# A two-layer transformer on eight cores: who makes the first tile's cosine products, and when angles, sines and one norm are done

**Profile.** One profiled execution on the slowest core, in us unless ns is written; L12 is line 12 of the kernel. 1 busy time (PEld: TensorE's weight loads), 2 busy tenths in 40 slices (PEclk: granted clock), 3 DMA queues, 4 the chain that ended last, 5 costly groups with the idle time before them and its releaser, 6 DMA issues.

```text
span 3950.6 us, 62132 instructions; the slowest of 8 cores (3934.6 to 3950.6 us)
## 1 busy us (share of the span) xinstructions
PE 3534.0 (89%) x20336; PEld 1653.5 (42%) x20336; DVE 1873.8 (47%) x3719; ACT 1850.6 (47%) x2730; POOL 217.4 (6%) x256
## 2 busy tenths in 40 slices
PE   5599799897999979899899988999899997989979
PEld 2334344343444434444344444444344443444434
DVE  4555454553536533355453654556354563434442
ACT  4453543545535456544533544354554545554341
POOL 2401200000000000000100010000100001000000
PEclk9599999998999999999999999999899999999989
DMA  9289967431235312254235332353223431114414
GB/s 197 59 201 204 213 125 186 153 119 54 86 102 172 133 49 70 71 170 139 80 108 171 132 119 70 107 177 132 69 79 104 168 134 55 69 66 149 135 59 149
DMA packets 161517, 477.41 MB, mean 121 GB/s; under 512 B 17176, under 2 KB 17432, under 8 KB 161208
## 3 DMA queue, kind: packets, MB, share of 16 engines
q1 hardware_dynamic: 143560, 424.96, 32.1%
q0 software_dynamic: 17648, 48.47, 8.2%
HBM read 455.90 MB, written 65.93 MB: 132 GB/s over the span
## 4 chain that ended last, share of the span: by engine, by line
PE 70%; DVE 8%; DMA 7%; ACT 7%; issue 6%; SPq 1%; DVEq 0%; POOL 0%; ACTq 0%; POOLq 0%
PE ps L840 25%; PE ps L852 14%; PE ps L743 7%; PE ps L828 6%; PE ps L806 5%; PE ps L780 4%; ACT PT L971 3%; DMA wscr<-V 2%; PE ps L764 2%; PE ps L869 2%; DMA wscr<-ring 2%; DMA wscr<-KT 2%; PE ps L864 1%; ACT rstd L913 1%; PE ps L756 1%
## 5 line engine op out<-in xcount | busy, mean ns | idle before, releaser
L840 PE MATMUL ps<-hF,ring 128*128 128x512 bf16 x4976 | 1206.0, 382 | 22.5 <-DVE hF L1041 15.2
L971 ACT ACTIVATE PT<-ps 128x1024 bf16<-128x1024 f32 (+1 forms) x764 | 698.7, 915 | 678.7 <-PE ps L782 485.1
L840 PEld LDWEIGHTS ps<-hF,ring 128*128 128x128 bf16 x4976 | 459.7, 98 | 558.3 <-issue 94.2
L852 PE MATMUL ps<-arena,ring 128*128 128x512 bf16 x2585 | 589.0, 381 | 15.0 <-DVE xT L1077 12.6
L806 PE MATMUL ps<-V,PT 128*128 128x129 bf16 x4352 | 367.7, 226 | 18.7 <-DVE PT L1099 9.9
L852 PEld LDWEIGHTS ps<-arena,ring 128*128 128x128 bf16 x2585 | 249.4, 98 | 313.8 <-issue 27.9
L806 PEld LDWEIGHTS ps<-V,PT 128*128 128x128 bf16 x4352 | 287.8, 101 | 153.3 <-issue 78.1
L780 PE MATMUL ps<-q,KT 64*128 64x512 bf16 (+3 forms) x640 | 230.8, 361 | 108.3 <-ACT PT L971 107.8
L1095 DVE TENSOR_TENSOR arena<-ps,sg 128x512 bf16<-128x512 f32 x352 | 243.5, 692 | 113.0 <-PE ps L840 83.5
L1051 DVE SCALAR_TENSOR_TENSOR qnb<-ps,prm,rstd 128x512 bf16<-128x512 f32 x208 | 155.9, 749 | 280.6 <-ACT rstd L915 280.3
L939 ACT ACTIVATE sqb<-xT 128x512 bf16<-128x512 f32 x256 | 153.6, 622 | 247.5 <-DVE xT L1073 154.6
(11 more groups left out here) (145 smaller groups left out, 3945.5 us busy)
## 6 DMA issues: line engine op xcount, KB each, us to landing
ring<-wscr SPq DMA_DIRECT2D x461, 512.0 KB, 3.5
ring<-wscr SPq DMA_DIRECT2D x217, 352.0 KB, 3.5
xT<-x SPq DMA_DIRECT2D x64, 256.0 KB, 6.6
out<-xT SPq DMA_DIRECT2D x64, 256.0 KB, 4.6
ring<-w POOLq DMA_DIRECT2D x29, 512.0 KB, 13.5
wscr<-ring SPq DMA_DIRECT2D x29, 512.0 KB, 10.7
KT<-w POOLq DMA_DIRECT2D x22, 512.0 KB, 16.5
wscr<-KT SPq DMA_DIRECT2D x22, 512.0 KB, 12.7
```

The lines of the kernel that those rows point to most:

```text
L840: last = eng.matmul(bank(p.bank[grp]), lhsT=slab(it, kc * 256 + colo, 128), rhs=hF[:, kc, :], start=(kc == 0), stop=(kc == 7))
L852: last = eng.matmul(bank(p.bank[grp]), lhsT=slab(it, (kc % 11) * 128, 128), rhs=arena[:, kc, :], start=(kc == 0), stop=(kc == NHC - 1))
L971: eng.activation(out=PT[slot["pt", it]][:].rearrange("p (c n) -> p c n", c=2)[:, :, 0:N], in_=ps[:, b * 512:(b + 2) * 512].rearrange("p (c ...
```

**Old kernel.**

| what | value |
|---|---|
| time, median of 3 (lowest, highest) | 3958.59 us (3956.53, 3986.97) |
| the profiled execution: its time, the span of its slowest core | 3952.15 us, 3950.6 us |
| spans of the 8 cores | 3934.6 to 3950.6 us |
| busy share of the span: PE, DVE, ACT, POOL | 89%, 47%, 47%, 6% |

**Reference program.**

```python
def rope_tables(positions):
    inv = 1.0 / (ROPE_THETA ** (jnp.arange(0, HEAD_DIM, 2, dtype=jnp.float32) / HEAD_DIM))
    ang = positions.astype(jnp.float32)[..., None] * inv
    return jnp.cos(ang), jnp.sin(ang)

def apply_rope(x, cos, sin):
    ...
    return jnp.concatenate([x1 * c - x2 * s, x2 * c + x1 * s], axis=-1).astype(x.dtype)

def reference(x, positions, ...):
    cos, sin = rope_tables(positions)
    for l in range(DEPTH):                      # DEPTH = 2
        h = rms_norm(x, attn_norm[l])
        if l < N_A:                             # layer 0: causal attention over 2048 tokens
            x = x + diff_attention(h, cos, sin, ...)
        else:                                   # layer 1: window of 128, shared keys and values
            kw, vw = shared_kv(x, cos, sin, kv_norm, w_kv, k_norm)
            x = x + swa_sink_attention(h, cos, sin, ..., kw, vw)
        x = x + swiglu(rms_norm(x, ffn_norm[l]), w_gate_up[l], w_down[l])
    return x
```

**Patch.**

- The cosine products of tile 0 in layer 0 (16 jobs) go from POOL to DVE. POOL keeps those of layer 1. The items at which POOL issues the casting loads stay where they were.
- Both groups of angles are reduced one after the other by POOL; the sine of group 1 and the load of tile 1's tables go from the middle of tile 0's attention to its end, and the sine of group 2 goes behind the feed-forward norm of tile 0.
- Group 2's four working buffers are in `xT[1]` instead of `hF`, so POOL no longer waits for the stores of group 1 (`trig_kept[1]`), and the loads of tile 1's input wait for the stores of group 2 (`trig_kept[2]`).
- In step 1, layer 0's gate stream runs 40 entries instead of 20 before the input norm of tile 2 (the third such norm) begins.

```diff
@@ make_plan, start of step s == 0 @@
         if s == 0:
             p.put("lam", 0)
-            more = []
+            for g in range(1, (NT + 6) // 4):
+                attn[36 * g:36 * g] = [(0.01, lambda g=g: p.put("angle", g))]
             if NT > 1:
-                p.put("angle", 1)
-                more += [lambda: p.put("sine", 1), lambda: p.put("trig", 1)]
-            if NT > 5:
-                more.append(lambda: p.put("angle", 2))
-                attn.append((0.01, lambda: p.put("sine", 2)))
-            attn[36:36] = [(0.01, thing) for thing in more]
+                attn += [(0.01, lambda: p.put("sine", 1)), (0.01, lambda: p.put("trig", 1))]
@@ make_plan, after the feed-forward norm of layer 0 @@
         nf(A, "f0")
+        if s == 0 and NT > 5:
+            p.put("sine", 2)
         run(rest[8:])
...
-            split = 20
+            split = 40 if s == 1 else 20
             run(only(main[:split]))
@@ build_program, angle_room @@
+        if g == 2:
+            return xT[1][:, i, :]
         return hF[:, 2 * i:2 * i + 2, :].rearrange("p a b -> p (a b)").bitcast(F32)
@@ build_program @@
-    on_pool = {it for it in p.items if it[0] == "rot" and (it[2] == 1 or it[1] == 0)}
+    on_pool = {it for it in p.items if it[0] == "rot" and it[2] == 1}
@@ vector_program, nx @@
                 if w == "f0":
 
+                    if NT > 1:
+                        q.wait_ge(trig_kept[1], 32 * len(group_tiles(1)))
                     for g in range(1, (NT + 6) // 4):
-                        q.wait_ge(trig_kept[g], 32 * len(group_tiles(g)))
+                        q.wait_ge(trig_turn[g], 2)
@@ angles @@
         q.wait_ge(pos_in[g], 16 * len(group_tiles(g)))
-        if g == 2:
-            q.wait_ge(trig_kept[1], 32 * len(group_tiles(1)))
@@ sync_program, xin @@
                 if t >= 2:
                     q.wait_ge(x_out[t % 2][c], 16 * (t // 2))
+                elif t == 1 and NT > 5:
+                    q.wait_ge(trig_kept[2], 32 * len(group_tiles(2)))
```

**Effect.** About level: a run takes 0.3% less time than it did.

The change makes the kernel a little faster: 3953.02 us against 3963.34 us before (medians of 20 runs each), a ratio of 0.997 with a 95% interval of 0.9959 to 0.9982, which is 12 us (7 to 16). Executions in which one half of the chip ran at a lower clock are left out of every ratio; they are in the medians.

What follows compares the result with a forecast made beforehand. PE was taken to bound the kernel, with the change acting on its waits. From 3958.6 us, 7 us (kept of 14 at the start) and 10 us (step 1) were subtracted: 3941.6, say 3942 us, range 3926 to 3962.

Steps and rivals of the forecast that it cites:

- The wait of 11.43 us goes, and DVE takes the product in time that it spent waiting: Start: with cosine products on DVE, PE's 11.43 us wait goes; DVE adds about 0.7 us a job in waiting time.
- 3 us from the sine of the first group of angles: First attention: table loads and sine hold ACT from 140.28 to 145.2 us; moved to its end, counted as 3 us gained.
- The sine of the second group (tiles 5 to 7) costs nothing: Before the first gate: ACT has 6.47 us idle and the sine needs about 3.7, so no cost.
- the strongest way to a slower kernel: SP stands before group 2's sines until about 210 us; first weight pass ends 20 us later, 3968 us with step 1's gain.
- tile 1's input starting no earlier: Loads of tile 1's input, now behind the sines of group 2, start no earlier than before; no separate size given.
- one discount: PE reaches the first gates some 14 us earlier, but not all stays; the forecast keeps 7 us.
- 7 of 14 us are lost to DMA engines that are 87% busy or more: From 200 to 450 us: busy DMA engines and waits through casting loads and stores; 7 of the 14 us kept.
- PE waits longer for POOL's queue at 415 us: At 415 us PE already waits 6.19 us for POOL's queue of loads; an early PE waits longer there.
- 20 more gate entries ahead of tile 2's norm give 10 us: Step 1: PE's 14.65 us wait for squares of tile 2's input is covered; counted as 10 us.
- the discount on weight loads: Step 1: weight loads behind tile 2's input in SP's queue come due sooner, so 10 us counted of the 14.65 us wait.

**Why the forecast was right in its range, and where its steps missed.**

The main cause of the gain is that tile 0's cosine products left POOL's queue. With that edit alone the kernel took 0.9972 of the time before (0.9956 to 0.9989), and with the whole change but these products back on POOL it took 1.0004 (0.9994 to 1.0015). POOL stood in front of a casting load (a weight slab's first read, cast to bf16) until a store had freed the slot, the product was queued behind it, and PE waited 11.43 us for what came of it. On DVE the wait is gone, although POOL now stands there for 16.63 us.

Point by point:

- *The wait of 11.43 us goes, and DVE takes the product in time that it spent waiting.* Right. The product takes 0.69 us on DVE, and PE's wait before the ninth rotary job is 0.83 us. The first output projection came 13.9 us earlier with this edit alone. That is more than the wait, a term that the forecast didn't have: behind the wait the granted clock was 0.50, and the seven jobs that follow took 26.2 us before and 23.6 after.
- *3 us from the sine of the first group of angles (tiles 1 to 4) leaving the middle of the attention.* Right for PE: with the products on DVE the first output projection came another 2.8 to 3.9 us earlier. But it reaches nothing else. SP then has eight small stores and two table loads ahead of the first slab store, where it had six stores before, and the slab that PE waits for later comes no earlier.
- *The sine of the second group (tiles 5 to 7) costs nothing.* This is the step that failed worst. It was looked at on ACT, where it is indeed nearly free (ACT is still idle for 4.06 us before the first gate). On SP, which issues in order, it holds tile 1's input until 208.57 us, with 19 us between the stores before and the input behind. The harm is in what stands behind the input: the next slab store was issued 1.2 us later than in the kernel before, where the one ahead of the hold had been 16.4 us earlier. POOL's casting loads wait for such stores, and from there on they had a lead of about 8 us over the kernel before, against 12 to 14 in the three kernels that had the cosine products on DVE and no hold. With this sine moved back to the end of the attention the down projection ended 3.6 us earlier, and with the cosine products on DVE alone 4.2 us earlier, which is little more than the 3.2 us between two executions of one kernel. Over the whole execution the cost shows where the products stayed on POOL: with the longer split and the moved sines the kernel took 2.1 us more than the one before, with the longer split alone 4.3 us less (means over the cores, standard errors 1.1 and 1.4). The forecast named this hold as the strongest way to a slower kernel, at 20 us. In the sum it stands only as tile 1's input starting no earlier, one of two reasons for one discount, and the stores behind it are left out there. It is real, and about 4 us in size at the end of the down projection. The Trainium skill, "DMA: Bandwidth & Descriptors", section "Two DMAs through the same engine are not ordered", says that one has to wait for the first transfer's completion semaphore before the dependent one is issued. SP's timeline has this wait: six stores issued by 202.6 us, the last of them landed at 208.50, and the input issued at 208.57.
- *7 of 14 us are lost to DMA engines that are 87% busy or more, and to the chain of casting loads and stores.* The size was nearly right by luck: 16.9 us gained in the start and 8.1 left at the end of the down projection. The chain is what carries the loss (POOL stood 17.83 us for a store before the load that PE waited for), but busy DMA engines are not its cause. The cosine products alone, with the same busy DMA engines, kept 12.3 of 13.9 us, and the 1.6 us lost are within what two executions of one kernel show. A busy phase moves forward with the transfers that begin it. What it doesn't follow is a PE that is early while its transfers are not.
- *PE waits longer for POOL's queue at 415 us.* Not seen. The two rotary jobs there waited 4.5 us together before and 4.4 us after (means of six cores). The longer wait came earlier, at the casting load of the down projection: 12.6 us instead of 3.5 (medians).
- *20 more gate entries ahead of tile 2's norm give 10 us.* Too much by double: the stretch from tile 1's first output projection to its last down projection became 4.5 us shorter in the whole change, 5.5 and 5.6 us with the split alone, and 3.8 us where the split was added to the cosine products. The wait before tile 2's norm fell by 10 us as forecast, but 5.15 us of new waits came up, mostly among the rotary jobs of tile 2, which have 20 gate entries fewer to hide behind. The forecast had put the discount on weight loads.

The sum was 17 us (3942 us) and 12 us were measured. The range, 3926 to 3962 us, held the 3953.02 us.

Two things stay open. That the change without its sine part is faster in time than the whole change isn't shown (0.9965 and 0.997, each well inside the other's interval). And behind tile 1's pass through layer 0 the four kernels with the cosine products on DVE needed 3098.6 to 3100.6 us on average, and the four executions without 3094.4 to 3096.7 us, though the work is the same there. Single cores spread over 10 us and more in each, but the two groups don't overlap; what gives back these 2 to 6 us isn't known.

**What to carry to other kernels.**

An engine's queue that issues DMAs which wait for slots is a bad place for compute on which PE depends: what counted here was less how long the product takes there (1.17 us against 0.69) than what stood before it (13.15 us). When work is moved, follow it on every in-order queue that it passes, the one that issues its stores above all; a gap on the computing engine says nothing about them. And a stream that is started later beside the same partner is covered less at its other end.

**What the runs showed of the hardware that was not expected.**

A phase in which the DMA engines are busy for 87% or more of the time over some 200 us was taken for a fixed end time. It wasn't: with the cosine products on DVE alone a casting load near its start was issued 14.0 us earlier (232.1 us before), and the one that PE waits for in the down projection 13.5 us earlier (323.5 before). From the issue of this load to the sum that needs it 14.7 to 16.2 us passed in all eight traces, however early it was issued.

A wait of PE cost more than its length. The granted clock was 1.00 before PE's wait of 11.43 us and 0.50 behind it, and a matmul of 128x512 that took 0.38 us at the higher clock took 0.59 us and more there.
